# Twenty of the sixty early input tiles of an expert layer in plain fp32

## What was changed

Tile 0, tiles 16 to 23 and every third of tiles 24 to 55 (24, 27, ..., 54; eleven) are multiplied in plain fp32, 8 products of 128x128 by 128x256 straight from the ring, without a high and a low part. Neither ScalarE nor VectorE touches their blocks. The counts that the waits are made of are reduced by the tiles left out. In step 0 the query and the input tile both read plain x, and the wait for the split x comes behind them. The other 40 early tiles, and all after them, go as before.

```diff
+PLAIN = [u for u in range(AHEAD) if u < 1 or QUERIES <= u < QUERIES + U_PICK or QUERIES + U_PICK <= u < QUERIES + U_PICK + U_SPREAD and u % 3 == 0]
...
+def splits_to(u):
+    return u - sum(p < u for p in PLAIN)
...
+                def plain_in(u, blk):
+                    wait_filled(blk)
+                    if u >= 2:
+                        pe.wait_ge(gelu_made, u + (KEYS * lb - 1))
+                    for k in range(KD):
+                        last = mm(ps[:, 4 + u % 2, 0:T], ring[:, blk[0], k * P:(k + 1) * P], x[:, LAT, k, :],
+                                  start=(k == 0), stop=(k == KD - 1))
+                    last.then_inc(block_used, 1)
+
+                def early_in(u, blk):
+                    if u in PLAIN:
+                        plain_in(u, blk)
+                    else:
+                        go_in(u, u % 2, blk, w_base + splits_to(u) + 1)
...
                 def first_query_and_input(b):
                     wait_filled(b[0])
-                    pe.wait_ge(w_low, w_base + 1)
+                    wait_filled(b[1])
                     for k in range(KD):
-                        split_ready(k)
                         x_ready(k)
...
-                        input_last = passes(ps[:, 4, 0:T], b[1][3], k * P, [x_split[:, i, k, :] for i in range(2)],
-                                            k == 0, k == KD - 1)
+                        input_last = mm(ps[:, 4, 0:T], ring[:, b[1][0], k * P:(k + 1) * P], x[:, LAT, k, :],
+                                        start=(k == 0), stop=(k == KD - 1))
...
             def ahead(l, u):
 
+                if u in PLAIN:
+                    return
...
             def early_low(l, u):
+                if u in PLAIN:
+                    return
...
                 key_of(PH - 2)
-                early_low(l, QUERIES + 4)
...
-                early_low(l, QUERIES + 5)
-                early_low(l, QUERIES + 6)
                 dve.wait_ge(k_keep, 2 * (l - 1))
                 tables()
-                early_low(l, QUERIES + 7)
```

More of the change, by code:

```diff
@@ L236, in split_before @@
             return total
-        total += 0 if n else weight_blocks(tensor)
+        total += 0 if n else weight_blocks(tensor) - (len(PLAIN) if tensor.startswith("peer") else 0)
     raise KeyError(stage)
@@ L1168, in go_in @@
                     last.then_inc(block_used, 1)
+                def plain_in(u, blk):
[11 more added lines that the diff above has]
+                        go_in(u, u % 2, blk, w_base + splits_to(u) + 1)
                 def go_out(j, ph, blk, opens=False, final=False):
                     pe.wait_ge(coef_ready, j + (KEYS * lb + 1))
-                    pe.wait_ge(w_low, blk[2] + (w_base - first - QUERIES + 1))
+                    pe.wait_ge(w_low, blk[2] + (w_base - first - EARLY + splits_to(AHEAD) + 1))
                     token_rows(ph, blk, opens, final)
@@ L1195, in early_input @@
                 def early_input(u):
-                    place.steps(pe, 1, 1, lambda _, par, b: go_in(u, u % 2, b[0], b[0][2] + (w_base - first - QUERIES + 1)))
+                    place.steps(pe, 1, 1, lambda _, par, b: early_in(u, b[0]))
                 def first_query_and_input(b):
                     wait_filled(b[0])
-                    pe.wait_ge(w_low, w_base + 1)
+                    wait_filled(b[1])
                     for k in range(KD):
-                        split_ready(k)
                         x_ready(k)
@@ L1207, in first_query_and_input @@
                             query_last.then_inc(block_used, 1)
-                        input_last = passes(ps[:, 4, 0:T], b[1][3], k * P, [x_split[:, i, k, :] for i in range(2)],
-                                            k == 0, k == KD - 1)
+                        input_last = mm(ps[:, 4, 0:T], ring[:, b[1][0], k * P:(k + 1) * P], x[:, LAT, k, :],
+                                        start=(k == 0), stop=(k == KD - 1))
                     input_last.then_inc(block_used, 1)
-                    n_split[0] += 1
                 place.steps(pe, 1, 2, lambda _, par, b: first_query_and_input(b))
+                split_ready(KD - 1)
+                n_split[0] += 1
                 score(0)
@@ L1216, in peer @@
                     place.steps(pe, 1, 1, lambda _, par, b: query(m, b[0]))
-                    place.steps(pe, 1, 1, lambda _, par, b: go_in(m, m % 2, b[0], w_base + m + 1))
+                    place.steps(pe, 1, 1, lambda _, par, b: early_in(m, b[0]))
                     score(m)
@@ L1228, in both @@
                     go_out(j, ph, b[0], opens)
-                    go_in(j + AHEAD, bank, b[1], b[1][2] + (w_base - first - QUERIES + 1))
+                    go_in(j + AHEAD, bank, b[1], b[1][2] + (w_base - first - EARLY + splits_to(AHEAD) + 1))
                 place.steps(pe, 1, 2, lambda _, par, b: both(0, 0, 0, b, opens=True))
@@ L1694, in _ @@
                 enter(act, f"out{l}{LAT}")
-                norm(f"out{l}{LAT}", LAT, l, 1, "split", lambda: (ahead(l, 0), ahead(l, 1)))
+                norm(f"out{l}{LAT}", LAT, l, 1, "split", lambda: ahead(l, 1))
                 peer(l)
@@ L1920, in early_low @@
             def early_low(l, u):
+                if u in PLAIN:
+                    return
                 name = f"hidden{l}"
                 place.at = first_block(name) + (2 * u + 1 if u < QUERIES else u + QUERIES)
-                place.steps(dve, 1, 1, lambda _, par, b: low_of(b[0], split_before(name) + u + 1))
+                place.steps(dve, 1, 1, lambda _, par, b: low_of(b[0], split_before(name) + splits_to(u) + 1))
             def low_of(b, split):
@@ L2250, in both @@
                     for blk in b:
-                        low(blk, blk[2] + (w_base - first - QUERIES + 1))
+                        low(blk, blk[2] + (w_base - first - EARLY + splits_to(AHEAD) + 1))
                 def tail(j, blk):
                     weighed(j, blk, 2)
-                    low(blk, blk[2] + (w_base - first - QUERIES + 1))
+                    low(blk, blk[2] + (w_base - first - EARLY + splits_to(AHEAD) + 1))
                 place.at = first + EARLY
@@ L2346, in _ @@
                 plain_sum(f"out{l}{LAT}")
-                norm(f"out{l}{LAT}", LAT, l, 1, "split", lambda: (early_low(l, 0), early_low(l, 1)))
+                norm(f"out{l}{LAT}", LAT, l, 1, "split", lambda: early_low(l, 1))
                 peer(l)
```

## The program it belongs to

```python
def peer_ffn(x, w_q, subkeys, u_tab, v_tab):
    ...
    def block(xb):
        q = (xb @ w_q).reshape(n, PEER_HEADS, 2, PEER_HALF).astype(jnp.float32)
        s = jnp.einsum('nhpc,pkc->nhpk', q, sk)
        sv, si = lax.top_k(s, PEER_TOPK)
        cand = sv[:, :, 0, :, None] + sv[:, :, 1, None, :]
        ...
        fv, fi = lax.top_k(cand.reshape(n, PEER_HEADS, PEER_TOPK * PEER_TOPK), PEER_TOPK)
        ...
        gw = jax.nn.softmax(fv, axis=-1)
        u = u_tab[eid]
        act = jax.nn.gelu(jnp.einsum('nhkd,nd->nhk', u, xb).astype(jnp.float32), approximate=False)
        coef = (gw * act).astype(x.dtype)
        return jnp.einsum('nhk,nhkd->nd', coef, v_tab[eid])
```

## Where the time went without the edit

| what | us |
|---|---|
| median of 3 runs | 3421.4 (3420.99 to 3423.98) |
| the profiled execution, its own time | 3424.86 |
| its span | 3423.2 |
| TensorE busy over the span | 3168.7 (93%) |
| VectorE busy over the span | 2086.5 (61%) |
| second expert layer, queries (2532 to 2656): TensorE, VectorE busy of 124 us | 113.06, 104.67 |
| its end of the picks (2656 to 2694): TensorE, VectorE busy of 38 us, TensorE clock | 25.68, 34.00, 0.91 |
| its spread (2694 to 2834): TensorE, VectorE busy of 140 us, TensorE clock | 139.79, 140.00, 1.00 |

### One profiled run, no edit

One profiled execution on the slowest core, in us unless ns is written; L12 is line 12 of the kernel. 1 busy time (PEld: TensorE's weight loads), 2 busy tenths in 40 slices (PEclk: granted clock), 3 DMA queues, 4 the chain that ended last, 5 costly groups with the idle time before them and its releaser, 6 DMA issues.

```text
span 3423.2 us, 52685 instructions
## 1 busy us (share of the span) xinstructions
PE 3168.7 (93%) x20312; PEld 2727.1 (80%) x20312; DVE 2086.5 (61%) x3718; ACT 1249.0 (36%) x1886; POOL 111.4 (3%) x135
## 2 busy tenths in 40 slices
PE   6978998999979999698999999999799899999998
PEld 2548988986759978487998999887588799999886
DVE  1474554553446530469986666784539996666686
ACT  1143433441234421132554444432422454444433
POOL 0020000000000000013000000000003100000000
PEclk8989999999989999799999999999899999999999
DMA  7703543547214533033566666674234466666674
GB/s 287 265 1 111 184 159 120 187 148 253 80 50 170 186 131 117 25 120 122 204 230 222 221 205 204 226 243 142 77 105 142 156 239 230 206 222 207 214 240 136
DMA packets 190525, 580.70 MB, mean 170 GB/s; under 512 B 16768, under 2 KB 61824, under 8 KB 185504
## 3 DMA queue, kind: packets, MB, share of 16 engines
q1 hardware_dynamic: 185120, 541.04, 46.5%
q10 hardware_dynamic: 4608, 33.56, 2.3%
q0 software_dynamic: 640, 4.00, 0.3%
HBM read 543.92 MB, written 34.60 MB: 169 GB/s over the span
## 4 chain that ended last, share of the span: by engine, by line
PE 82%; DVE 11%; ACT 3%; DMA 1%; issue 1%; ACTq 0%; DVEq 0%; SPq 0%; POOL 0%; POOLq 0%
PE ps L933 29%; PE ps L968 26%; PE ps L924 4%; PE ps L811 4%; PE ps L766 4%; PE ps L1183 3%; DVE w_split L1928 2%; PE ps L814 2%; PE ps L903 1%; ACT arena L1453 1%; PE ps L954 1%; PE ps L888 1%; DVE arena L1713 1%; PE ps L705 1%; DVE arena L2141 1%
## 5 line engine op out<-in xcount | busy, mean ns | idle before, releaser
L933 PE MATMUL ps<-x_split,w_split 128*128 128x256 f32 x9312 | 1195.4, 286 | 59.5 <-DVE w_split L1928 45.9
L933 PEld LDWEIGHTS ps<-x_split,w_split 128*128 128x128 f32 x9312 | 1166.3, 194 | 86.0 <-issue 45.8
L1928 DVE TENSOR_TENSOR w_split<-ring,w_split 128x1024 fp32r<-128x1024 f32 x710 | 868.5, 1226 | 541.5 <-ACT w_split L1514 540.6
L1514 ACT ACTIVATE w_split<-ring 128x1024 fp32r<-128x1024 f32 x710 | 749.8, 1058 | 818.7 <-PE ps L968 443.1
L968 PE MATMUL ps<-w_split,h_split 128*128 128x512 f32 x3864 | 915.7, 391 | 4.4 <-DVE w_split L1928 4.4
L968 PEld LDWEIGHTS ps<-w_split,h_split 128*128 128x128 f32 x3864 | 713.8, 188 | 145.7 <-issue 4.8
L1576 ACT ACTIVATE arena<-ps 128x256 f32<-128x256 f32 (+1 forms) x256 | 98.6, 385 | 460.5 <-PE ps L933 460.4
L924 PE MATMUL ps<-arena,ring 128*128 128x256 f32 (+1 forms) x672 | 153.9, 393 | 11.6 <-ACTq L1306 7.2
L811 PE MATMUL ps<-arena,ring 128*128 128x512 f32 (+1 forms) x416 | 153.3, 523 | 11.4 <-DVE arena L2304 6.1
L924 PEld LDWEIGHTS ps<-arena,ring 128*128 128x128 f32 (+1 forms) x672 | 132.7, 198 | 33.1 <-issue 12.2
L811 PEld LDWEIGHTS ps<-arena,ring 128*128 128x128 f32 x416 | 80.2, 195 | 74.6 <-issue 68.1
(11 more groups left out here) (268 smaller groups left out, 2364.6 us busy)
## 6 DMA issues: line engine op xcount, KB each, us to landing
ring<-in_peer_u SPq DMA_DIRECT2D x256, 512.0 KB, 3.9
ring<-in_peer_v SPq DMA_DIRECT2D x256, 512.0 KB, 4.2
ring<-in_ffn_in SPq DMA_DIRECT2D x132, 512.0 KB, 3.3
ring<-in_ada SPq DMA_DIRECT2D x96, 512.0 KB, 6.3
ring<-in_ffn_out SPq DMA_DIRECT2D x66, 512.0 KB, 3.2
spread_rows<-arena ACTq DMA_DIRECT2D x32, 1024.0 KB, 3.9
arena<-spread_rows SPq DMA_DIRECT2D x20, 1536.0 KB, 8.3
ring<-in_pq SPq DMA_DIRECT2D x32, 512.0 KB, 3.2
```

The source lines that it names most:

```text
L933: last = mm(dst, w_split[:, w, wp, at:at + P], rhs[rp], start=(first and i == 0), stop=(final and i == 2), skip_group_check=shared)
L1514: f(w_split[:, w, 0, :], ring[:, slot, :], ACT.Copy).then_inc(w_high, 1)
L1928: v.tensor_tensor(w_split[:, w, 1, :], ring[:, slot, :], w_split[:, w, 0, :].bitcast(F32), ALU.subtract).then_inc(w_low, 1)
```

## A guess before measuring

VectorE was taken to set the pace up to the last pick, and TensorE in the spread once tiles go plain. 3.9 + 0.3 - 1.6 = 2.6 us a layer, 5.2 in two: 3416 us, 8 in 10 between 3409 and 3421.

## Timing with the edit

New time over old: 0.998, so close to no change.

The changed kernel takes 3416.6 us, the median of 12 runs (3411.8 to 3428.1), against 3425.3 us for the one before over 12 runs (3418.1 to 3430.6). The ratio is 0.998, with a 95% interval of 0.997 to 0.9989: 4 to 10 us faster. The spans of these two are 3423.2 and 3415.7 us, 7.5 apart.

What follows compares the result with a forecast made beforehand.

Steps and rivals of the forecast that it cites:

- The gain at the end of the picks: Tiles 16 to 20, up to the last pick: their splits leave VectorE; spread starts 3.9 us earlier a layer (2 to 6).
- What goes back to the clock: Picks' turn after TensorE idles some 7 us: 1.5 to 3 us go back to the slower clock, 0.5 to plain tile 21.
- The split of tile 23, behind the tables: End of the picks, behind VectorE's tables: leaving out this split gives 1.1 us.
- The spread: 31 steps with eleven plain tiles: TensorE becomes the limit at 4.6 us a step, 1.6 us lost a layer (0 to 5).
- Step 0: Start of the expert layer: it starts before the low part of x is there, 0.3 us gained.
- The end of the spread: Behind the last spread step: held by the DMA round trip, the same as before.
- The strongest way to the other side: Split step needs TensorE's full 4.54 us, spread loses 6 us a layer, clock cuts picks' gain to 2 us: 3428 us.

## Afterwards

### Why the prediction was right, and which of its terms were off

Forecast were 3416 us, 3409 to 3421, and 5.2 us gained, as a gain at the end of the picks less a smaller loss in the spread. Measured were 3416.6 us, though against 3425.3 for the kernel before over 12 runs and not the 3421.4 of 3 runs: 8.7 us gained by the medians, 0.2%, with an interval of 4 to 10. The time was met partly by luck: the base it was counted from was 3.9 us low, and two errors of opposite sign cancelled in part, the gain at the end of the picks forecast 0.9 and 1.0 us too small and the loss in the spread 1.4 us too small in each layer. In the profiled pair the stretches that the forecast speaks of gave 4.0 us, not 5.2, and 3.5 more came from stretches that it held unchanged. Of these, 1.5 are the first output tile of the first expert layer, which took 4.52 us, in part at the lower clock, in the profiled execution of before and 3.00 in that of the changed kernel; with only tile 0 and tiles 16 to 20 plain it took 4.38, so that it isn't shown to come from the change.

**Main cause.** The kernel is faster because five splits of about 1.2 us left VectorE's run up to the last pick, in which the trace of before shows VectorE without a wait from the last score on (busy for 29.8 of 30.3 us). The picks were ready 6.1 us sooner a layer (24.00 us behind the last score, not 30.12), and the spread started 4.8 and 4.9 us sooner. With only tile 0 and tiles 16 to 20 plain, the last spread step came 4.4 us sooner a layer and the kernel was 13 us faster than before (0.9961, 0.9946 to 0.9975). Twice 4.4 is 8.8 us, inside that interval of 8.6 to 18.5; what the median has beyond it isn't accounted for. With only tile 0 and the three tiles behind the last pick plain the spread started 1.0 us sooner.

**The gain at the end of the picks: right in kind, 3.9 forecast, 4.8 and 4.9 measured.** Forecast was that four splits come off whole and that the fifth hides GpSimd's last product, 5 us together. The fifth paid as well: the product took 3.23 us and not 4.05 once no split ran beside it, and a product of VectorE next to it (L2201, L2226 after) 0.43 and not 0.93, for a reason that no run here isolates. VectorE waits only 0.61 us for GpSimd. It is 6.1 and not 5. The forecast's own terms (5, less 1.5 to 3, less 0.5, plus 1.1) make 2.6 to 4.1, so 3.9 stood near their upper end.

**What goes back to the clock: forecast 1.5 to 3 us and 0.5 for the plain tile 21, measured 2.43 together.** TensorE idled 6.13 us, and the turn of the picks took 2.93 us where it took 1.50. With tiles 21 to 23 split again the path from the turn to the copied picks was 7.76 us (1624.74 to 1632.50) against 6.01 before, so 1.75 is the clock, and the other 0.7 the plain tile 21 at it. The trace has the clock at 0.50 in the turn. "TensorE: Matmul & The Clock Gate" of the Trainium skill, section "What's actually happening", says that the throttled clock is the default and that activity releases it. The trace agrees as far as a turn after 6.13 us of idling has it and one without a wait hasn't.

**The split of tile 23, behind the tables: forecast 1.1, measured 1.14.** VectorE's first table now starts straight behind the small ones.

**The spread: right in kind, and mis-sized: 1.6 us a layer lost by forecast, 2.98 measured.** This is the term that was furthest off. Forecast was that VectorE's 4.54 us a step falls to a mean of 4.15, and that TensorE, at 4.4 a step, becomes the limit at 4.4 + 0.59/3 = 4.6. TensorE did become the limit; the mean is 4.64 (143.78/31). Part of the miss is in the sum: thirty-one steps hold eleven plain tiles, and 31 x 4.4 + 11 x 0.59 is 142.9 us, 2.1 over the 140.8 of before and not 1.6. The other 0.9 is in the sizes: a split step needs 4.42 us of TensorE from start to start, not 4.4, and a plain one 5.03, not 4.99 (20 x 4.42 + 11 x 5.03 = 143.7). The 4.4 was nearly right, but it was taken from TensorE starting 0.1 us behind VectorE's release, which doesn't say how long TensorE had waited; no row shown ahead of the forecast has that 0.1. What does say it is the run with tile 0 and tiles 16 to 20 plain: where the tables were ready ahead of TensorE, split steps came every 4.43 us, and 4.54 once they were not. So TensorE had 0.11 us a step to spare, and a plain tile asks for 0.60 more. With the eleven split again, and tile 0 and the eight beside the picks plain, the spread fell to 140.8 and the kernel took 3410.8 us, 0.9964 of before. They are a loss of 3.0 us a layer, and VectorE's 11 us of leisure bought nothing in the spread.

**Step 0: forecast 0.3 us gained, measured 0.2 lost and 0.45 gained.** It starts 1.03 us sooner, but a plain slice costs more: at the lower clock 1.71 us against 1.49, at the full one 0.86 against 0.79. The first number is of the first layer, the second of the second, and as the part of step 0 that runs at the lower clock differs between layers and executions, they say little about tile 0. No run had tile 0 alone split.

**The end of the spread: forecast the same as before, measured 1.98 and 0.59 us shorter, and this is open.** The routing weights go to memory and come back here. DMA issues of the first layer before (start, us to issue), and then after:

```profile
1784.92 0.33 ACTq L1592 DMA_DIRECT2D spread_rows<-arena  x1
...
1790.62 0.62 SPq L551 DMA_DIRECT2D arena<-spread_rows  x1
```

```profile
1784.31 0.33 ACTq L1616 DMA_DIRECT2D spread_rows<-arena  x1
...
1788.17 0.62 SPq L558 DMA_DIRECT2D arena<-spread_rows  x1
```

From the store's issue to the read's it was 5.7 us and then 3.9; in the second layer of before it was 3.9 (2839.16 to 2843.01). The stretch from the last spread step to the first output tile took 17.0 to 17.1 us in all four layers with plain tiles in the spread, and 17.0 to 19.0 in the eight without, three of them under 17.4. The early read isn't all of it: with tile 0 and tiles 16 to 20 plain the read was issued 3.9 us behind the store in the first layer, and the stretch still took 18.4. It may be that a lighter spread shortens it by half a microsecond, or that it varies from execution to execution; twelve layers don't tell.

**The strongest way to the other side** (a split step needs TensorE's full 4.54 us, 6 us a layer lost, and the slower clock eats the picks' gain down to 2 us) did not happen: it needs 4.43, and 4.8 to 4.9 us were left of the gain.

### What to carry to other kernels

A trade of one engine's work for another's has to be judged stretch by stretch: the same trade was worth over 4 us a layer where VectorE ran unbroken to a result that all waited for, and cost 3 us where both engines were full. Where two engines both look full, look for steps in which the one has fallen behind and finds its input ready: their length is what it needs by itself (here 4.43 us), and the rest of the usual step (4.54) is all that it has to spare. Here that was 0.11 us a step, and a plain tile asked for more than five times as much. Before work is taken from the engine that the other waits for, ask where the other will idle instead, as its clock may be at the lower level when the result comes.

### What the runs showed of the hardware

- 8 plain fp32 products of 128x128 by 128x256 took 3.51 us in the chain at full clock, 24 fp32r products of the same shape 2.92: a ratio of 1.20, with the weight loads in it.
- The clock after a wait isn't a matter of that wait alone. Tile 23 behind the same 1.95 to 1.96 us of waiting took 3.11 us in the kernel before, 4.60 in the one with only tile 0 and the spread's tiles plain, and 4.59 and 3.10 in the two layers of the one with tile 0 and tiles 16 to 20 plain.
- GpSimd's 4 products of 128x256 took 4.05 us beside VectorE's split and 3.23 without it. A product of VectorE (128x256, L2201) that began while GpSimd's was still running took 0.93 us in the first case and 0.43 in the second.
